# Scaling the softmax rows of the second attention on ScalarE instead of VectorE

## The diff under test

In the stage IN_CB alone, the scaling moves from VectorE to ScalarE. VectorE still inverts the row sum, now without a drain behind it, and signals a new semaphore. In round n ScalarE, between the exponential of step n and the copy of step n-3, waits for that signal and scales the rows of step n-1 in place, by a copy with a scale per row. The other attention stages keep the scaling on VectorE.

```diff
@@ class Places @@
-        def __init__(self, scores, turned, n_turned, probs, parts=None, late=False):
+        def __init__(self, scores, turned, n_turned, probs, parts=None, late=False, act_scales=False):
+            self.act_scales = act_scales
...
     IN_CB = Places(lambda n, w: B[n % 2][:, 0:w], lambda m, a, b: B[(2, 3, 6)[m % 3]][:, a:b], 3,
-                   lambda m, w: (SG[:, 0, 0:w], SG[:, 1, 0:w], TMP[:, 0:w], T[:, 0, 0:w])[m % 4], PT_CB)
+                   lambda m, w: (SG[:, 0, 0:w], SG[:, 1, 0:w], TMP[:, 0:w], T[:, 0, 0:w])[m % 4], PT_CB,
+                   act_scales=True)
...
@@ attend_act_parts @@
                act.activation(p, p, ACT.Exp, bias=MX[:, n % 4:n % 4 + 1], scale=-1.0,
                               accum_out=SUM[:, n % 4:n % 4 + 1]).then_inc(exp_done, 1)
+            if at.act_scales and 1 <= n < len(steps) + 1:
+                m = n - 1
+                w = steps[m]["width"]
+                act.wait_ge(rs_done, r0 + (m + 1))
+                act.activation(at.probs(m, w), at.probs(m, w), ACT.Copy, scale=RSUM[:, m % 4:m % 4 + 1]
+                               ).then_inc(nrm_done, 1)
             for m in turned_at(n - at.copied, len(steps), at.late):
...
@@ attend_dve_parts @@
                 dve.wait_ge(exp_done, n0 + (m + 1))
-                dve.reciprocal(RSUM[:, m % 4:m % 4 + 1], SUM[:, m % 4:m % 4 + 1])
-                dve.drain()
-                dve.tensor_scalar(at.probs(m, w), at.probs(m, w), RSUM[:, m % 4:m % 4 + 1], None,
-                                  ALU.mult).then_inc(nrm_done, 1)
+                inverted = dve.reciprocal(RSUM[:, m % 4:m % 4 + 1], SUM[:, m % 4:m % 4 + 1])
+                if at.act_scales:
+                    inverted.then_inc(rs_done, 1)
+                else:
+                    dve.drain()
+                    dve.tensor_scalar(at.probs(m, w), at.probs(m, w), RSUM[:, m % 4:m % 4 + 1], None,
+                                      ALU.mult).then_inc(nrm_done, 1)
```

More of the change, by code:

```diff
@@ L618, in build @@
     nrm_done = sem("probs_ready")
+    rs_done = sem("row_sum_inverted")
     tr_done = sem("probs_transposed")
@@ L1205, in attend_pe_parts, with attend_act_parts @@
             yield
-    def attend_act_parts(act, steps, n0, h0, s0, y_of, jobs, waits, at, hook=None):
+    def attend_act_parts(act, steps, n0, h0, s0, y_of, jobs, waits, at, hook=None, r0=0):
         act.drain()
@@ L1544, in layer_act @@
         attend_act(act, cb_steps, l * N_STEPS + N_A, l * HEADS + 6, l * JOBS + len(a_jobs), layer_y, cb_jobs,
-                   lambda j: [(post_done, l * N_POSTS + (N_POSTS + 2)), (k4_in, l * 16 + 16)], IN_CB, hook=out_hook)
+                   lambda j: [(post_done, l * N_POSTS + (N_POSTS + 2)), (k4_in, l * 16 + 16)], IN_CB, hook=out_hook,
+                   r0=l * len(cb_steps))
         for m in range(KT):
```

## What the kernel has to compute

```python
def dsa_attention(q, k, v, q_idx, k_idx, w_idx):
    ...
        s = jnp.einsum('bqhd,bqkhd->bhqk', qb, ksel).astype(jnp.float32) * (d ** -0.5)
        s = jnp.where(valid[:, None], s, NEG)
        p = jax.nn.softmax(s, axis=-1).astype(v.dtype)
        return jnp.einsum('bhqk,bqkhd->bqhd', p, vsel)
...
def mla_attention(c_q, c_kv, k_rope, q_norm, kv_norm, w_uq, w_ukv, pos):
    ...
        s = jnp.where((kchunk[None, :] <= tc[:, None])[None, None], s, NEG)
        p = jax.nn.softmax(s, axis=-1).astype(v.dtype)
        return jnp.einsum('bhqs,bshd->bqhd', p, v)
```

## The kernel as it stood

| what | value |
|---|---|
| median of 3 runs | 4099.19 us (4090.66 to 4112.65) |
| profiled execution, its time | 4099.46 us |
| profiled execution, span | 4096.5 us |
| TensorE matmul busy | 3840.3 us, 94% of the span |
| VectorE busy | 1941.2 us, 47% |
| ScalarE busy | 1495.4 us, 37% |
| first layer, 740 to 760 us: TensorE, VectorE, ScalarE busy | 14.16, 14.78, 11.13 us of 20 |
| first scaling of a step of the stage, layer 1 | 701.3 us |
| last one, layer 2 | 2019.1 us |
| second layer, VectorE idle before the 40 subtractions of L1273 | 30.4 us |

### One profiled run, no edit

The page is one execution under the profiler, slowest core; times in us unless marked ns, Lnnn a source line. Parts: engine busy times, 40 slices in busy tenths (PEclk is TensorE's granted clock), DMA queues, the critical chain, the costliest instruction groups (busy, mean ns, idle before and its releaser), DMA issues.

```text
span 4096.5 us, 48273 instructions
## 1 busy us (share of the span) xinstructions
PE 3840.3 (94%) x17196; PEld 3035.6 (74%) x17196; DVE 1941.2 (47%) x3222; ACT 1495.4 (37%) x2459; POOL 381.8 (9%) x332
## 2 busy tenths in 40 slices
PE   8999997799999999987899998899999999899999
PEld 6887664578888887665688887787777777677887
DVE  4433457654334423567554334335544444645652
ACT  3222343432223223333332234425634554533221
POOL 0100001101001101011101021011100000100110
PEclk9999998899999999997899999999999999999999
DMA  4333221033323333211033334131122113222332
GB/s 119 94 96 113 69 59 47 10 90 97 97 92 94 96 97 115 59 44 40 24 99 95 108 100 112 37 89 47 47 63 71 47 47 95 75 82 87 94 96 97
DMA packets 484450, 321.93 MB, mean 79 GB/s; under 512 B 10928, under 2 KB 464176, under 8 KB 483280
## 3 DMA queue, kind: packets, MB, share of 16 engines
q1 hardware_dynamic: 479616, 301.81, 25.3%
q0 software_dynamic: 3536, 16.13, 1.2%
q10 hardware_dynamic: 1152, 2.10, 0.1%
HBM read 310.82 MB, written 8.52 MB: 78 GB/s over the span
## 4 chain that ended last, share of the span: by engine, by line
PE 73%; DVE 8%; ACT 7%; issue 6%; DVEq 4%; DMA 1%; POOLq 0%; ACTq 0%; POOL 0%; SPq 0%
PE bank L235 21%; PE bank L237 20%; PE bank L236 20%; ACT w_hi L220 2%; DVE w_lo L227 1%; PE bank L1191 1%; DVEq L2509 1%; PE bank L1202 1%; PE bank L1194 1%; PE bank L2206 1%; PE bank L1193 1%; PE bank L1175 1%; PE bank L977 1%; DVEq L1016 1%; DVE s_ring L2514 1%
## 5 line engine op out<-in xcount | busy, mean ns | idle before, releaser
L235 PE MATMUL bank<-h_hi,w_hi 128*128 128x512 f32 x3064 | 1231.4, 402 | 67.9 <-DVE h_lo L389 25.1
L227 DVE TENSOR_TENSOR w_lo<-w_raw,w_hi 128x1024 fp32r<-128x1024 f32 (+1 forms) x571 | 742.5, 1302 | 1036.2 <-ACT w_hi L220 1033.0
L237 PE MATMUL bank<-h_lo,w_hi 128*128 128x512 f32 x3128 | 1230.6, 393 | 0.0
L236 PE MATMUL bank<-h_hi,w_lo 128*128 128x512 f32 x3064 | 1204.6, 393 | 0.0
L220 ACT ACTIVATE w_hi<-w_raw 128x1024 fp32r<-128x1024 f32 (+1 forms) x571 | 591.5, 1038 | 622.1 <-DMA w_raw<-in_ffn_w_down 315.7
L235 PEld LDWEIGHTS bank<-h_hi,w_hi 128*128 128x128 f32 x3064 | 579.5, 189 | 235.1 <-issue 100.0
L237 PEld LDWEIGHTS bank<-h_lo,w_hi 128*128 128x128 f32 x3128 | 591.3, 189 | 131.1 <-issue 2.0
L236 PEld LDWEIGHTS bank<-h_hi,w_lo 128*128 128x128 f32 x3064 | 580.0, 189 | 114.7 <-issue 2.2
L235 PE MATMUL bank<-g_hi,w_hi 128*128 (+1 forms) x880 | 342.4, 389 | 2.3 <-DVE gu_ring L2525 2.3
L236 PE MATMUL bank<-g_hi,w_lo 128*128 (+1 forms) x880 | 342.3, 389 | 0.0
L237 PE MATMUL bank<-g_lo,w_hi 128*128 (+1 forms) x880 | 342.3, 389 | 0.0
(11 more groups left out here) (452 smaller groups left out, 4605.0 us busy)
## 6 DMA issues: line engine op xcount, KB each, us to landing
w_raw<-in_w_in SPq DMA_DIRECT2D x105, 512.0 KB, 3.8
w_raw<-in_ffn_w_gate SPq DMA_DIRECT2D x88, 512.0 KB, 3.8
w_raw<-in_ffn_w_up SPq DMA_DIRECT2D x88, 512.0 KB, 3.8
w_raw<-in_ffn_w_down SPq DMA_DIRECT2D x88, 512.0 KB, 3.4
w_raw<-in_w_mix SPq DMA_DIRECT2D x50, 512.0 KB, 3.9
w_raw<-in_w_up SPq DMA_DIRECT2D x44, 512.0 KB, 3.7
w_raw<-in_w_branch SPq DMA_DIRECT2D x32, 512.0 KB, 3.9
w_raw<-in_w_down SPq DMA_DIRECT2D x22, 512.0 KB, 3.2
```

What stands on the lines that cost most here:

```text
L227: dve.tensor_tensor(WL[:, slot(c), 0:w], RAW[:, slot(c), 0:w], WH[:, slot(c), 0:w].bitcast(F32), ALU.subtract).then_inc(w_lo, 1)
L235: pe.matmul(bank, wh, xh, start=start, stop=False)
L236: pe.matmul(bank, wl, xh, start=False, stop=False)
L237: return pe.matmul(bank, wh, xl, start=False, stop=stop)
```

## On the chip

The kernel now needs 0.99% more time.

| what | before | after |
|---|---|---|
| median of 6 runs each | 4095.73 us (4090.66 to 4112.65) | 4135.76 us (4129.7 to 4142.78) |
| ratio of the runs | | 1.0099, 95% interval 1.0084 to 1.0114 |
| profiled execution, time and span | 4099.46 us, span 4096.5 us | 4130.08 us, span 4128.1 us |

The change costs 40.0 us in the medians; the interval of the ratio makes that 34 to 47 us. The two profiled executions differ by 31.6 us of span.

What follows compares the result with a forecast made beforehand. The prediction took a loop through VectorE and ScalarE (maximum, exponential, copy, subtraction), not TensorE, to set the pace. 1.33 us per head, ten heads in two layers, added 27 us to 4099: 4126 us, range 4106 to 4148.

Steps and rivals of the forecast that it cites:

- What VectorE loses buys almost nothing: Attention stage: VectorE's old scaling lies beside the loop, since the subtraction waits for ScalarE's copy anyway (28.6 us, first layer).
- The row sum is inverted in time, no new wait: Attention stage: the row sum is inverted during the exponential, and transposes read the probabilities two rounds later; no new wait.
- The prices of the single rounds: ScalarE's scaling between exponential and copy: 0.36, 0.36 and 0.61 us for 128, 256 and 512 columns, 1.33 us per head.
- three of four rounds pay, in all ten heads, and the fourth hides its scaling: ScalarE, both layers: three rounds per head pay 1.33 us, 27 us in all; the 384 column scaling hides behind TensorE's transposes.

## Looking back

### Why the prediction was right, and what was mis-sized

**The forecast of slower, 4126 us with a range of 4106 to 4148, held: 4135.76 us.** The main cause is the place of ScalarE's scaling. It stands between the exponential and the copy in a loop in which VectorE's subtraction and next maximum wait for that copy. A head has four rounds, whose exponentials are 128, 256, 384 and 512 columns wide. The scaling pushes the copy back by 0.61, 0.29 and 0.40 us in most of the first three kinds, and the stage of the two layers took 254.60 us instead of 226.89. With the scaling put behind the copy in those three kinds of round and left ahead of it in the fourth, where ScalarE mostly waits for TensorE anyway, the kernel took 4104.71 us beside 4096.77 us for the kernel before, and the stage 229.02 us, though ScalarE did all the same work. And a second copy at the same place in the kernel before, with the scaling still on VectorE, took 4128.87 us beside 4098.75.

**"What VectorE loses buys almost nothing" was right.** The subtraction waited for ScalarE's copy already in the kernel before, so time freed on VectorE lengthens that wait. With no scaling on either engine the kernel took 4097.36 us beside 4098.75 us, while the waits before the 80 subtractions rose from 59 to 100.3 us. The Trainium skill's page Perfetto Trace Analysis, section Identifying the Most-Contended Engine, advises to optimize the engine with the highest occupancy first. In this stage VectorE was busier than ScalarE (78.16 against 49.21 us of the first layer's 111.80), and relieving it brought 0.12% with an interval that reaches 0; here the order of the loop decided, not the occupancy.

**"The row sum is inverted in time, no new wait" was right.** ScalarE waited 0.9 us for the signal in the whole span, before 80 scalings.

**The prices of the single rounds were right within 0.07 us.** I had taken 0.36, 0.36 and 0.61 us for 128, 256 and 512 columns from the exponential and from another scaled copy; the trace shows 0.29, 0.40 and 0.61, in sum 1.30 instead of 1.33 us. The Trainium skill's page ScalarE: Activation LUTs, section What ACT_TABLE_LOAD costs, gives 186 ns + 0.833 ns per column, 93 ns more for each per-row pointer operand, and an overlap of 93 ns between neighbours; an estimate from it is 0.29, 0.40 and 0.61 us, and the trace agrees (scalings of 384 to 497 ns up to 256 columns, 707 ns for 512).

**The step that was mis-sized is "three of four rounds pay, in all ten heads, and the fourth hides its scaling": 27 us forecast from 4099, 40.0 us measured between the medians.** In the profiled stage the step's 27 us met 27.7, but that is luck: two errors had opposite signs. The three paying rounds brought 20.4 us, not 27. In the second and third round of each layer nothing is copied yet, and VectorE's maximum, scaling and selection work were the loop there, so that losing the scaling shortened them by 0.37 and 0.45 us. In some others the next maximum had already waited for TensorE's scores, which covers part or all of the scaling (one round of 2.84 us even became 2.37). The fourth rounds, for which I had booked nothing, grew by 7.3 us. There the first head's 384 column scaling is not hidden (3.32 to 3.82 us in each layer, at a clock of 0.50 in both kernels). Most of the rest is TensorE's clock, which the forecast had left out: three fourth rounds whose granted clock fell from 1.00 to 0.62, 0.50 and 0.50 took 4.93, 4.60 and 3.42 us instead of 3.52, 2.86 and 2.17, 4.4 us in sum, while fourth rounds at 1.00 in both kernels grew by 0.09 us at most. With the scaling placed by the round, the second of the three, with the same scaling at the same place, took 2.93 us at 1.00. In the profiles the second of the products by the values, over 512 columns, takes 0.63 us at the lower level (1.2 GHz) and 0.39 us at the full one (2.4 GHz). TensorE does the same work in a longer round and had idled longer before it, in the second of those rounds 3.58 us instead of 1.65.

**How much the clock is worth.** The mean granted clock of the stage fell from 0.85 and 0.81 to 0.73 and 0.74. I had guessed ahead of the last runs that all beyond 20 to 24 us would be the clock. With six added products per head that keep TensorE busier, the clock was 0.89 in the kernel before and 0.87 and 0.86 in the changed one, and the stages still differed by 24.7 us. That doesn't settle the clock's share, because the fourth rounds of this pair were not at an equal clock (2.63 us at 1.00 against 3.75 at 0.74 in the sixth head of the first layer). The single rounds of the unfilled pair put it at about 6 of the 27.7 us, an estimate: the 4.4 us above, and 1.35 us net in the sixth head's round of 256 columns (2.11 us at 1.00 to 3.68 at 0.87 in the first layer, 4.15 to 3.94 in the second). That leaves some 22 us to the longer loop. So the guess fits the stage, but not the whole time, where the filled kernels were still 34.1 us apart (4088.15 and 4122.24 us); in their profiles 6.0 us of it lie between the two stages, where the programs are alike and the clock was 0.974 in one and 0.970 in the other. A low clock also comes without the change: with no scaling on either engine the first layer's stage ran at 0.73. But all four profiled stages with added ScalarE work ahead of every copy (the changed kernel, and the kernel before with a second copy) ran at 0.73 or 0.74.

**What stays open.** The profiled pair differs by 31.6 us, 27.7 of it in the stage, the medians by 40.0. The six executions after lie in two clusters, three near 4130 us at a mean granted clock of 0.959 to 0.960 and three near 4142 us at 0.955 to 0.957. The median lies between the clusters, and the profiled execution is of the one near 4130. Where the other loses its clock was not traced, and why one program's clock differs from execution to execution is not shown. Nor is the rest of 3 to 16 us (interval of the ratio) between the scaling placed by round and the kernel before explained in full: of the profiled stage, 1.0 us is the first heads and 2.4 us two rounds at a lower clock, and the first three kinds of round were 2.4 us shorter.

### What to carry to other kernels

Before moving work to the engine that is less busy, follow one turn of the loop and see which engine waits for which just there: an engine that is 44% busy (49.21 of 111.80 us) can still be the one that everybody waits for. On an engine that runs its program in order, place added work right behind the instruction that others wait for and ahead of a wait of its own, and look at each kind of round alone: the place behind the copy, free in three kinds of round, cost 0.5 us in the fourth, and with every scaling put there the kernel took 4119.43 us. Work that fills an engine's wait can be free, and taking it away then brings little: here 4097.36 us without the scaling beside 4098.75. And look at the third engine too: with the longer loop of VectorE and ScalarE went a lower clock of TensorE, 0.73 and 0.74 instead of 0.85 and 0.81.

### What was not expected of the hardware

The added TensorE work made the kernel before faster, 4088.15 beside 4096.77 us (ratio 0.9983, 0.9971 to 0.9995): six products per head in TensorE's longest wait, whose results nobody uses, and the stage took 218.23 us instead of 226.89, at a granted clock of 0.89 instead of 0.85 and 0.81. And one program in its two layers can run at different clocks: with no scaling at all the stage took 116.94 us at 0.73 in the first layer and 112.14 us at 0.82 in the second, nearly 5 us apart for the same instructions.
